# Layer one of a hybrid trunk in three regions instead of two, the first with the activations as the stationary operand

## The chip, the cores and the metric

The kernel runs on one core of one Trainium2 chip. The time is device microseconds of one launch, from the first to the last instruction and what lies around them. Engines are called as in the profile: PE (matmul; PEld is its weight load), DVE, ACT, POOL, and SP, whose queue issues loads.

## The reference

Two layers over 640 tokens of width 1024, float32: 512 of one prompt and 8 streams of 16. Each layer has a token mixer and a table of experts:

```
mod = silu(c) @ w_mod + b_mod                      # six shift, scale and gate vectors of a layer
h = rmsnorm(x, ln1_w) * (1 + sc1) + sh1
z, xbc, dt, lx, ly, g_ssd, g_lru = split(h @ w_in)
y_ssd = rmsnorm(ssd_scan(silu(conv(xbc)), dt) * silu(z))
y_lru = rglru(conv(lx)) * gelu(ly)
x += g1 * ((sigmoid(g_ssd) * (y_ssd @ w_br_ssd) + sigmoid(g_lru) * (y_lru @ w_br_lru)) @ w_out)
h = rmsnorm(x, ln2_w) * (1 + sc2) + sh2
q = h @ peer_wq; top 16 of 128 keys twice per head, top 16 of their 256 sums, 8 heads
x += g2 * sum over the 128 picked experts e of  gelu(h . u[e]) * gate[e] * v[e]
```

A last rmsnorm closes the trunk. The scan and the two convolutions run along the prompt, so a tile of tokens needs the state that the tile ahead of it left. Layer two needs a token's finished x.

## The kernel before

Tokens lie in five tiles of 128; tile 4 holds the streams. Activations are kept transposed, xT and hT: channels on the partitions, tokens along the row. The program is one list, PLAN (L195, made by `plan`, L144), that every engine walks. An entry is a **pair** of picks and a few **steps** of the mixer.

- **Pairs.** Each token of a tile has 128 picks; a unit is one pick of all 128 tokens. POOL gathers it with one indirect DMA of 128 rows of 8 KB (u and v side by side) into one of eight places of `ring` (L659). DVE takes the dot product with h (L1968), ACT makes gelu, weight and a diagonal matrix (L1428 to L1438), PE adds it up with eight matmuls of 32 by 256 a pair (L1067) and frees the place. Tile s has 64 pairs; ten tiles (five of each layer) make 640 pairs. POOL runs ahead as far as the ring's eight places go.
- **Steps.** A region of the mixer is a range of tiles taken together. Its steps are numbered, and the stages lie one after another: N1 (norm), X (xbc projected, convolved), S (the scan, six steps a tile), Z, LX, LRU (with LY), M (gates and branches, merged), OUT, N2, and Q (queries, scores, picks). `bases` (L75) has where each begins.
- **Regions.** There are four. Each layer's first mixes tiles 0 to 2 and puts out tiles 0 and 1; its second mixes tiles 3 and 4 and puts out 2 to 4 (`FIRST`, `COUNT`, `CUT`). Each region reads all of its layer's weights: 90 tiles of 128 by 1024 floats (512 KB) and eight of gates (128 KB). SP loads them into four slots `wslot`, a new one when the tile four back has been used (L501).
- **A projection** (`project`, L672) takes one weight tile: eight matmuls, weights stationary, activations streaming past, so 384 or 256 columns each. The result stands with channels on the partitions.
- **Modulation.** 24 slabs of w_mod (2 MB each) come through the memory of `ring` before any gather; PE takes each in one step of region 0 (L704) and sums it in a later one (L712), by the table MOD_AT.
- **The first gather.** Step Q+12 of region 0 finishes four of tile 0's eight heads, step Q+13 spreads the picks over the partitions (SP, L592), and from Q+14 on pairs go beside steps. `window` (L156) deals a list of steps over a list of pairs, in proportion to the table SHARE (L113):

```
    first = fresh + pairs_of(1)
    window(first[:-2], steps_of(1)[:half[1]], 0, len(first) - 2)
```

Region 1 up to step Q+14 lies beside 110 pairs (48 of tile 0 and 64 of tile 1, less two). Then come 14 pairs with its last steps, 38 pairs of tile 2 with no steps, 14 with an early part of layer two's first norm (EARLY, L94), and so on; at the very end pairs stand nearly alone.

Of the kernel before, what the change touches and what calls it, by code (L numbers as in the profile page):

```python
# [38 lines left out]
FIRST, COUNT = (0, 3), (3, 2)  # L39
T0 = (0, 3 * P)  # L40
NG = (3 * P, 2 * P)
PN = (3 * P, P)
REGIONS = 2 * DEPTH
# [3 lines left out]
CUT = (2, 2)  # L47

def out_first(r):  # L50
    return CUT[r // 2] if r % 2 else 0

def out_count(r):
    return NT - CUT[r // 2] if r % 2 else CUT[r // 2]

TILE0 = [NT * (r // 2) + out_first(r) for r in range(REGIONS)]
# [16 lines left out]
def bases(g):  # L75
    b = {"N1": 0, "X": 12}
    b["S"] = b["X"] + 13
    b["Z"] = b["S"] + (19 if g == 0 else 15)
    b["LX"] = b["Z"] + 8
    b["LRU"] = b["LX"] + 9  # L80
    b["M"] = b["LRU"] + 8
    b["OUT"] = b["M"] + 33
    b["Q"] = b["OUT"] + 18
    b["END"] = b["Q"] + 22
    b["N2"], b["QE"] = b["OUT"] + 9, b["Q"] + 18
    return b
# [7 lines left out]
EARLY = 2  # L94

def norm_of(n):

    return n + (n >= 2 * EARLY)

def part(n, early):

    if n == 2 * EARLY:
        return (n, 0, 2 * P) if early else (n + 1, 2 * P, 3 * P)
    return norm_of(n), 0, P * out_count(n // 2) if n % 2 else NG[n // 2 % 2]
# [37 lines left out]
def plan():  # L144
# [68 lines left out]
def loads_in(r, i):  # L213

    return sum(each for name, count, each in (("X", 10, 1), ("Z", 8, 1), ("LX", 8, 1), ("LRU", 8, 2), ("M", 32, 1), ("OUT", 8, 1), ("Q", 16, 1))
               if 0 <= i - BASE[r][name] < count)

# [16 lines left out]
def same_group(s):  # L235

    return s % NT not in (CUT[s // NT] - 1, NT - 1)
# [7 lines left out]
def choice_at(t):  # L245

    return PAIRS * (t - 1) + {1: 30, 3: 14, 4: -20, 6: 30, 8: 16, 9: 16}.get(t, 8)
# [47 lines left out]
def build(nc, a):  # L296
    ctx = ExitStack()
    with ctx:
# [23 lines left out]
        def at(name, n, i=0):  # L322

            return n * PER[name] + i + 1
# [93 lines left out]
        class Mixing:  # L418
# [3 lines left out]
            def __init__(self, g):  # L422
                N = NG[g]
                self.N, self.PN, self.t0, self.nt, self.sample = N, PN[g], T0[g], COUNT[g], g == 1
# [16 lines left out]
                else:  # L441
                    self.xbc, self.lx = room(X_AT, 10, ROW), room(L_AT, KT, ROW)
# [16 lines left out]
        class Output:  # L459

            def __init__(self, r):
                first, n = out_first(r), out_count(r)
                N = n * P
                self.N, self.t0, self.nt, self.sample = N, first * P, n, r % 2 == 1
# [5 lines left out]
                self.mixed, self.m1 = room(S_AT, KT, N), room(S_AT + KT * ROW, N)  # L471
                self.qT = room(S_AT, 2, 2, N)
# [3 lines left out]
        G = (Mixing(0), Mixing(1))  # L476
# [1636 lines left out]
```

## Time and profile before

| what | value |
|---|---|
| median of 3 runs | 4477.21 us (4465.02 to 4480.32) |
| the profiled execution | 4474.27 us, span 4472.5 us |
| PE busy | 3195.3 us (71%) |
| DVE busy | 2828.3 us (63%) |
| ACT busy | 1497.2 us (33%) |
| DMA, mean over the span | 360 GB/s, 1610.96 MB |
| granted clock of PE, mean | 0.803 |

### The profile page before, as it was taken

The page shows a single profiled execution, that of the slowest core. Times are in us where ns is not written, and L with a number is a line of the kernel's source. Part 1 is how long each engine was busy: PE and PEld are TensorE (multiplying, and loading weights), DVE is VectorE, ACT ScalarE, POOL GpSimd, SP SyncE. Part 2 cuts the span into 40 slices and gives each one's busy share as a digit, 9 for nine tenths or more (in the row PEclk, how much of TensorE's full clock was granted, in tenths as well). Part 3 has the DMA queues.
Part 4 walks back from the last instruction along what each step waited for, and adds up shares of the span by engine and source line. Part 5 has one row for each costly group of instructions (what it writes and reads, how often), then busy time and mean ns, then how long its engine had stood idle before and what let it go on. Part 6 is the DMA issues. An engine that isn't in the chain of part 4 may idle for free.

```text
span 4472.5 us, 62170 instructions
## 1 busy us (share of the span) xinstructions
PE 3195.3 (71%) x22770; PEld 1896.7 (42%) x22770; DVE 2828.3 (63%) x6601; ACT 1497.2 (33%) x4707; POOL 1455.9 (33%) x1298
## 2 busy tenths in 40 slices
PE   7899956888997644498988758879987444444443
PEld 4456844565554322254566535555544221111111
DVE  2422177875457977776754697875459885585554
ACT  2215114436223222444632325364232222232222
POOL 0000013322443344344433333323432444444342
PEclk9999977899998755599999878889998655555555
DMA  8343459999999999999999999989999899999997
GB/s 322 138 156 124 130 223 360 352 362 357 401 418 372 364 388 419 404 373 402 416 418 417 416 386 368 380 336 403 416 407 355 350 421 419 421 419 420 421 421 331
DMA packets 285244, 1610.96 MB, mean 360 GB/s; under 512 B 61786, under 2 KB 66704, under 8 KB 117900
## 3 DMA queue, kind: packets, MB, share of 16 engines
q0 software_dynamic: 184320, 1342.26, 73.5%
q1 hardware_dynamic: 80656, 256.81, 15.4%
q10 hardware_dynamic: 19964, 7.91, 0.6%
q8 instruction: 181, 2.97, 0.3%
q14 instruction: 123, 1.01, 0.1%
HBM read 1597.63 MB, written 7.91 MB: 359 GB/s over the span
## 4 chain that ended last, share of the span: by engine, by line
DMA 25%; PE 24%; DVE 20%; ACT 7%; issue 4%; POOL 2%; ACTq 0%; DVEq 0%; POOLq 0%; SPq 0%
DMA ring<-in_peer_uv,units 24%; PE psum L672 16%; DVE ring L1968 8%; PE psum L1067 5%; POOL ring L659 2%; DVE both L1830 1%; ACT diag L1438 1%; PE psum L1089 1%; DVE best L1836 1%; DVE best L1829 1%; DVE places L1829 1%; DVE best L1833 1%; DVE places L1836 1%; ACT L1320 1%; DVE best L1826 1%
## 5 line engine op out<-in xcount | busy, mean ns | idle before, releaser
L659 POOL DMA_INDIRECT ring<-in_peer_uv,units x1280 | 1452.7, 1135 | 2980.5 <-PE psum L1067 2135.7
L1968 DVE SCALAR_TENSOR_TENSOR ring<-ring,hrow 128x1024 f32<-128x1024 f32 x1280 | 1538.9, 1223 | 869.6 <-DMA ring<-in_peer_uv,units 811.7
L1067 PE MATMUL psum<-ring,diag 128*32 128x256 f32 x10240 | 922.5, 493 | 1021.2 <-ACT diag L1438 1020.9
L672 PE MATMUL psum<-hT,wslot 128*128 128x384 f32 (+1 forms) x4224 | 1249.6, 452 | 10.7 <-ACT hT L1153 3.1
L672 PEld LDWEIGHTS psum<-hT,wslot 128*128 128x128 f32 x4224 | 820.3, 198 | 418.5 <-issue 88.6
L1067 PEld LDWEIGHTS psum<-ring,diag 128*32 128x32 f32 x10240 | 327.5, 131 | 1547.3 <-ACT diag L1438 1207.7
L1428 ACT ACTIVATE gel<-hid 128x2 f32<-128x2 f32 x640 | 129.2, 202 | 1768.1 <-DVE ring L1968 1753.2
L672 PE MATMUL psum<-region,wslot 128*128 128x256 f32 (+1 forms) x1536 | 442.4, 442 | 4.7 <-ACT region L1326 3.6
L672 PEld LDWEIGHTS psum<-region,wslot 128*128 128x128 f32 x1536 | 290.7, 193 | 140.6 <-issue 26.0
L1438 ACT ACTIVATE diag<-pick,wgt 128x32 f32<-128x32 f32 x1280 | 331.7, 306 | 0.0
L1432 ACT ACTIVATE wgt<-gel,units 128x1 f32<-128x1 f32 x1280 | 307.3, 287 | 20.9
L1089 PE MATMUL psum<-ident,hT 128*32 128x128 f32 x3584 | 170.9, 352 | 123.0 <-ACT hrow L1457 115.6
L1089 PEld LDWEIGHTS psum<-ident,hT 128*32 128x32 f32 x3584 | 140.1, 144 | 168.8 <-issue 133.6
L1585 DVE SCALAR_TENSOR_TENSOR region<-region,vec 128x384 f32<-128x384 f32 (+1 forms) x144 | 81.0, 563 | 161.5 <-ACT region L1201 158.8
L1339 ACT ACTIVATE region<-psum 128x256 f32<-128x256 f32 (+1 forms) x64 | 27.8, 434 | 312.7 <-PE psum L672 312.7
L1968 DVE DVE_READ_ACCUMULATOR ring<-ring,hrow 128x1 f32 x1280 | 105.1, 82 | 0.0
L1428 ACT ACT_TABLE_LOAD x64 | 82.1, 1283 | 1.1
L1801 DVE SCALAR_TENSOR_TENSOR region<-region,psum 128x256 f32<-128x256 f32 (+1 forms) x32 | 15.6, 486 | 99.7 <-PE psum L672 99.7
L1725 DVE SCALAR_TENSOR_TENSOR region<-region,psum 128x384 f32<-128x384 f32 (+1 forms) x32 | 15.5, 486 | 90.8 <-ACT region L1283 90.8
L704 PE MATMUL psum<-ring,cT 128*32 128x512 f32 x384 | 47.9, 618 | 31.5 <-DMA ring<-in_w_modt 16.1
L1795 DVE SCALAR_TENSOR_TENSOR region<-region,psum 128x256 f32<-128x256 f32 (+1 forms) x32 | 15.6, 486 | 86.2 <-PE psum L672 49.5
L1162 ACT ACTIVATE region<-psum 128x512 f32<-128x512 f32 x24 | 14.3, 597 | 153.9 <-PE psum L712 141.8
(247 smaller groups left out, 2815.8 us busy)
## 6 DMA issues: line engine op xcount, KB each, us to landing
wslot<-in_w_tiles SPq DMA_DIRECT2D x360, 512.0 KB, 7.6
ring<-in_w_modt SPq DMA_DIRECT2D x24, 2048.0 KB, 9.1
ring<-in_peer_uv,units POOLq DMA_INDIRECT x1280, 14.1
wslot<-in_w_gate SPq DMA_DIRECT2D x32, 128.0 KB
region<-in_states_t SPq DMA_DIRECT2D x16, 256.0 KB, 10.9
region<-in_states_n SPq DMA_DIRECT2D x16, 256.0 KB, 11.3
out_new_ssd_sample<-region ACTq DMA_DIRECT2D x16, 256.0 KB, 17.5
xT<-in_x_t SPq DMA_DIRECT2D x1, 2560.0 KB, 9.4
```

Of the source, the lines that this page charges most:

```text
L659: pool.indirect_dma_start(ring[:, n, :], None, table, bass.IndirectOffsetOnAxis(ap=units[:, s % 2, block, 0, quad:quad + 1].bitcast(U32), ...
L672: last = pe.matmul(out, wslot[:, n % SLOTS, k * P:(k + 1) * P], src(k), start=k == 0, stop=k == KT - 1)
L704: last = pe.matmul(bank(5)[32 * q:32 * q + 32, :], cT[:, 2 * q + kk, :], w, start=kk == 0, stop=kk == 1)
L1067: last = pe.matmul(psum[c * BLOCK:(c + 1) * BLOCK, block % 2, block // 2 * 256:(block // 2 + 1) * 256], diag[:, n, :], ring[:, n, D + c * ...
L1089: last = pe.matmul(out[c * BLOCK:(c + 1) * BLOCK, :], v, ident[:], start=True, stop=True)
L1428: act.activation(gel[:, v], hid[:, v], ACT.Gelu_apprx_tanh).then_inc(E["gelu"], 1)
L1432: act.activation(wgt[:, c:c + 1], gel[:, c:c + 1], ACT.Copy, scale=units[:, s % 2, block, 1, quad + u:quad + u + 1])\
L1438: act.activation(diag[:, pick % RING, :], pick32[:], ACT.Copy, scale=wgt[:, pick % 16:pick % 16 + 1])\
L1585: st(dve.scalar_tensor_tensor(y, x[:, k:k + NY], w(k), y, ALU.mult, ALU.add))
L1829: st(dve.max_index(places[:, i, 0:8], vals[:, i, 0:8], src[:, i, :]))
L1836: st(dve.max_index(places[:, i, 8:16], vals[:, i, 8:16], work[:, i, :]))
L1968: dve.scalar_tensor_tensor(out=ring[:, n, 0:D], in0=ring[:, n, 0:D], scalar=1.0, in1=hrow[:, e % 2, :], op0=ALU.mult, op1=ALU.mult, accum_ ...
```

## The change

Layer one has three regions: region 0 is tile 0 alone, region 1 tiles 1 and 2, region 2 tiles 3 and 4. Each puts out the tiles that it mixes. Layer two keeps its two regions, now numbered 3 and 4; the early part of its norm is gone. The weights of layer one are read three times.

In region 0 only, `project_rows` and `project_turned` take two weight tiles at once: h (128 by 128) is stationary and 256 weight columns stream past. The result has tokens on the partitions. ACT copies it to `osb` (`stage`), and PE turns each half back with a transpose into the banks that the old code read. LY stays as it was, 128 columns wide. M takes 16 such projections instead of 32 and turns back only the merged result (`mixed_rows`, then `mixed`). Modulation moves to bank 2, and its last 12 slabs to every second step of Z, LX and LRU.

```diff
-FIRST, COUNT = (0, 3), (3, 2)
-CUT = (2, 2)
+LAYER = (0, 0, 0, 1, 1)
+FIRST, COUNT = (0, 1, 3, 0, 3), (1, 2, 2, 3, 2)
+OUT_FIRST, OUT_COUNT = (0, 1, 3, 0, 2), (1, 2, 2, 2, 3)
...
-MOD_AT = {**{c: c for c in range(4)}, **{BASE[0]["X"] + c: 4 + c for c in range(8)}, **{BASE[0]["Z"] + c: 12 + c for c in range(12)}}
+MOD_AT = {**{c: c for c in range(4)}, **{BASE[0]["X"] + c: 4 + c for c in range(8)},
+          **{BASE[0][name] + 2 * c: 4 * n + c for n, name in ((3, "Z"), (4, "LX"), (5, "LRU")) for c in range(4)}}
...
-    first = fresh + pairs_of(1)
-    window(first[:-2], steps_of(1)[:half[1]], 0, len(first) - 2)
-    window(first[-2:] + pairs_of(2)[:12], steps_of(1)[half[1]:], 0, 12)
-    window(pairs_of(2)[12:50], [], 0, 1)
-    window(pairs_of(2)[50:], [(EARLY, i - BASE[EARLY]["X"]) for i in range(BASE[EARLY]["X"])], 1, 13)
-    window(pairs_of(3, 4)[:124], steps_of(2)[:half[2]], 9, 124)
-    window(pairs_of(3, 4)[124:] + pairs_of(5)[:12], steps_of(2)[half[2]:], 0, 14)
+    window(fresh[:-2], steps_of(1)[:half[1]], 0, len(fresh) - 2)
+    window(fresh[-2:] + pairs_of(1)[:12], steps_of(1)[half[1]:], 0, 12)
+    free = pairs_of(1, 2)[12:]
+    window(free[:-2], steps_of(2)[:half[2]], 0, len(free) - 2)
+    window(free[-2:] + pairs_of(3)[:12], steps_of(2)[half[2]:], 0, 12)
+    free = pairs_of(3, 4)[12:]
+    window(free[:-4], steps_of(3)[:half[3]], 0, len(free) - 4)
+    window(free[-4:] + pairs_of(5)[:12], steps_of(3)[half[3]:], 0, 14)
...
+                def project_rows(n, src, out):
+
+                    ready(n)
+                    ready(n + 1)
+                    for k in range(KT):
+                        last = pe.matmul(out.rearrange("p (t c) -> p t c", t=2), src(k), wslot[:, n % SLOTS:n % SLOTS + 2, k * P:(k + 1) * P],
+                                         start=k == 0, stop=k == KT - 1)
+                    last.then_inc(projected, 2)
+
+                def project_turned(name, i, src, free):
+
+                    count = 16 if name == "Q" else 10 if name == "X" else 8
+                    for first in (0, 2) if i == 0 else (i + 2,):
+                        if first < count:
+                            project_rows(POS[0, name] + first, src, bank((TURNED[name] + first) // 2 % 2)[:, 0:2 * P])
+                    n = (TURNED[name] + i) // 2
+                    for half in range(2):
+                        pe.wait_ge(*free(i + half))
+                        pe.wait_ge(S["staged"], n + 1)
+                        pe.transpose(bank(3 + half)[:, 0:P], osb[:, n % 2, half * P:(half + 1) * P], ident[:]).then_inc(S["row_turned"], 1)
...
+                def stage(name, i):
+
+                    n = (TURNED[name] + i) // 2
+                    act.wait_ge(projected, POS[0, name] + i + 2)
+                    if n >= 2:
+                        act.wait_ge(S["row_turned"], 2 * n - 2)
+                    act.activation(osb[:, n % 2, :], bank(n % 2)[:, 0:2 * P], ACT.Copy).then_inc(S["staged"], 1)
...
-                            best_keys(s + 1, j, score(j, 1))
+                            if lay.nt > 1:
+                                best_keys(s + 1, j, score(j, 1))
```

The rows below are PE's order of instructions in stage Q of region 0, before. L672 is a projection, L1010 the scores of a head, L1067 a pair's matmuls.

```order
L672 MATMUL psum<-hT,wslot 128x256 x32
L1010 MATMUL psum<-kT,region 128x128 x4
L672 MATMUL psum<-hT,wslot 128x256 x16
L1010 MATMUL psum<-kT,region 128x128 x4
...
L1067 MATMUL psum<-ring,diag 32x256 x8
L672 MATMUL psum<-hT,wslot 128x256 x8
```

The same place of the change. L678 is a projection of two weight tiles, L692 turns results back, L1057 are the scores.

```order
L678 MATMUL psum<-wslot,hT 128x256 x16
L692 MATMUL psum<-ident,osb 128x128 x2
L678 MATMUL psum<-wslot,hT 128x256 x8
L692 MATMUL psum<-ident,osb 128x128 x2
L1057 MATMUL psum<-kT,region 128x128 x2
L678 MATMUL psum<-wslot,hT 128x256 x8
L692 MATMUL psum<-ident,osb 128x128 x2
```

A head's two weight tiles cost 8 matmuls instead of 16, plus two transposes, and the scores are of one tile instead of two.

Stage M of region 1 on PE, before: projections of 384 columns, and a pair behind each.

```order
L672 MATMUL psum<-hT,wslot 128x384 x8
L1067 MATMUL psum<-ring,diag 32x256 x8
L672 MATMUL psum<-region,wslot 128x384 x8
L1067 MATMUL psum<-ring,diag 32x256 x8
L672 MATMUL psum<-hT,wslot 128x384 x8
L1067 MATMUL psum<-ring,diag 32x256 x8
```

The same stage of the change (L670 is `project`, L1114 the pair's matmuls):

```order
L670 MATMUL psum<-region,wslot 128x256 x8
L1114 MATMUL psum<-ring,diag 32x256 x8
L670 MATMUL psum<-hT,wslot 128x256 x8
L670 MATMUL psum<-region,wslot 128x256 x8
L1114 MATMUL psum<-ring,diag 32x256 x8
L670 MATMUL psum<-hT,wslot 128x256 x8
L670 MATMUL psum<-region,wslot 128x256 x8
L670 MATMUL psum<-hT,wslot 128x256 x8
L1114 MATMUL psum<-ring,diag 32x256 x8
```

The projections are narrower, and a pair stands after every second or third of them.

## Rows read from the trace of the kernel before

**Rows 1.** The page: GB/s in 40 equal slices, and the total of the DMAs.
```profile
GB/s 322 138 156 124 130 223 360 352 362 357 401 418 372 364 388 419 404 373 402 416 418 417 416 386 368 380 336 403 416 407 355 350 421 419 421 419 420 421 421 331
DMA packets 285244, 1610.96 MB, mean 360 GB/s; under 512 B 61786, under 2 KB 66704, under 8 KB 117900
```

**Rows 2.** Instructions on the tile `units`: the gathers, and what POOL waited for.
```profile
L659 POOL DMA_INDIRECT ring<-in_peer_uv,units x1280: 934/941/3058, 622.7 to 4436.2; - x183
...
L592 SPq DMA_DIRECT2D units<-picked x224: 507/596/1313, 610.3 to 4039.0; - x112
...
  PE psum L1067: 2135.7, 605
  DMA units<-picked: 639.2, 3
```

**Rows 3.** The page's DMA queues: packets, MB, share of 16 engines; q0 holds the gathers.
```profile
q0 software_dynamic: 184320, 1342.26, 73.5%
```

**Rows 4.** Region 0's X; S; Z, LX; LRU; M; OUT; Q (us; busy; PEclk, DMA, GB/s).
```profile
54.30:136.00 81.70, 76.86 (x345) 41.50 (x346) 25.54 (x63) 20.50 (x45) 0.00 (x0) 0.97 0.71 265
136.00:196.40 60.40, 49.75 (x336) 26.26 (x334) 42.71 (x49) 13.62 (x26) 0.00 (x0) 0.89 0.03 10
196.40:328.50 132.10, 122.72 (x549) 68.42 (x546) 31.09 (x63) 24.03 (x51) 0.00 (x0) 0.99 0.49 184
328.50:384.80 56.30, 53.13 (x162) 29.83 (x160) 24.91 (x48) 50.08 (x65) 0.00 (x0) 1.00 0.31 94
384.80:503.10 118.30, 113.66 (x512) 98.96 (x512) 15.98 (x35) 16.37 (x28) 0.00 (x0) 0.97 0.46 147
503.10:545.40 42.30, 34.94 (x208) 30.10 (x208) 8.82 (x18) 9.07 (x18) 0.00 (x0) 0.91 0.35 112
545.40:622.70 77.30, 55.62 (x276) 48.78 (x272) 52.69 (x240) 8.77 (x19) 0.00 (x0) 0.88 0.31 92
```

**Rows 5.** Windows of the time with gathers, cut in four.
```profile
622.70:1600.00 977.30, 759.95 (x5400) 457.99 (x5400) 687.88 (x1771) 352.86 (x1131) 344.38 (x296) 0.85 0.94 372
1600.00:2616.00 1016.00, 750.70 (x5596) 452.36 (x5597) 701.59 (x1478) 391.54 (x1207) 405.90 (x345) 0.83 1.00 407
2616.00:3600.00 984.00, 767.46 (x5578) 458.67 (x5578) 711.40 (x1810) 361.41 (x1170) 354.35 (x308) 0.86 0.95 380
3600.00:4472.50 872.50, 380.36 (x3664) 164.31 (x3664) 514.05 (x990) 232.92 (x923) 348.04 (x333) 0.55 0.99 409
```

**Rows 6.** Windows: from the first gather to region 1's stage M, and that stage.
```profile
622.70:1063.10 440.40, 316.76 (x2565) 216.22 (x2565) 334.16 (x797) 203.31 (x608) 142.12 (x127) 0.80 0.93 358
1063.10:1278.60 215.50, 215.50 (x1283) 118.26 (x1279) 99.43 (x183) 60.92 (x214) 82.30 (x67) 0.99 1.00 403
```

**Rows 7.** Timeline of PE in the first norm: start, us, operation, count.
```profile
25.59 0.96 PE L712 MATMUL psum<-pick,region 128*128 128x9 f32 x8
27.30 1.92 PE L704 MATMUL psum<-ring,cT 128*32 128x512 f32 x16 [0.75 <-ACT region L1162]
...
44.05 10.40 PE L717 MATMUL psum<-wdt,hT 128*128 128x16 f32 x48 [5.80 <-ACT hT L1153]
```

**Rows 8.** Tile `wslot`, 380 to 503 us: weight loads.
```profile
DMA to landing us min/median/max: 3.4/3.6/3.7
```

**Rows 9.** Timeline of DVE in stage Q of region 0: keys of two tiles, then sums.
```profile
561.55 0.50 DVE L1826 MAX8 best<-psum 128x8 f32<-128x128 f32 x2 [21.46 <-PE psum L1010]
...
564.56 0.50 DVE L1826 MAX8 best<-psum 128x8 f32<-128x128 f32 x2
...
570.79 0.50 DVE L1826 MAX8 best<-psum 128x8 f32<-128x128 f32 x2
```

**Rows 10.** The page's costliest groups: busy, mean ns, idle before and releaser.
```profile
L1968 DVE SCALAR_TENSOR_TENSOR ring<-ring,hrow 128x1024 f32<-128x1024 f32 x1280 | 1538.9, 1223 | 869.6 <-DMA ring<-in_peer_uv,units 811.7
...
L1968 DVE DVE_READ_ACCUMULATOR ring<-ring,hrow 128x1 f32 x1280 | 105.1, 82 | 0.0
```

**Rows 11.** Groups by form in region 1's stage M, at a granted clock of 0.99.
```profile
L1067 PE MATMUL psum<-ring,diag 128*32 128x256 f32 x548 | 36.4, 385 | 0.0
```

More of the change, by code:

```diff
@@ L235, in same_group @@
 def same_group(s):
-    return s % NT not in (CUT[s // NT] - 1, NT - 1)
+    return s + 1 < TILES_E and s + 1 not in TILE0
 def within(s):
@@ L572, in weights @@
                             yield load(tile(l, TLY + j))
+                            if r == 0 and j == 1:
+                                mod_chunk(23)
                             yield load(a["w_gate"].rearrange("l k p c -> p (l k) c")[:, l * KT + j, :], 2 * P)
[L574 removed]
+                        for j in range(8 if r else 4):
                             for first in (TGS, TBS, TGL, TBL):
[L576 to L577 removed]
+                                for m in (j,) if r else (2 * j, 2 * j + 1):
+                                    yield load(tile(l, first + m))
+                        if r in OPENS:
                             keys(l)
@@ L703, in modulation @@
                             w = mod_slab[:, c % 4, (2 * q + kk) * 512:(2 * q + kk + 1) * 512]
-                            last = pe.matmul(bank(5)[32 * q:32 * q + 32, :], cT[:, 2 * q + kk, :], w, start=kk == 0, stop=kk == 1)
+                            last = pe.matmul(bank(2)[32 * q:32 * q + 32, :], cT[:, 2 * q + kk, :], w, start=kk == 0, stop=kk == 1)
                     last.then_inc(S["mod_main"], 1)
@@ L1128, in _, with norm @@
             def _(act):
-                def norm(n, i, squares, mean, early=False):
+                def norm(n, i, squares, mean):
                     r = n // 2
-                    lay, l = of_norm(n), r // 2
-                    m, lo, hi = part(n, early)
+                    lay, l = of_norm(n), LAYER[r]
+                    m, lo, hi = n, 0, lay.N
                     x = lambda k: xT[:, k, lay.t0 + lo:lay.t0 + hi]
@@ L1174, in fill @@
                     if not lay.sample:
+                        if not lay.opens:
+                            act.activation(x[:, 0:HIST], carry[:, j, :], ACT.Copy)
                         act.activation(x[:, HIST:lay.pad], o[:, 0:lay.N], ACT.Copy).then_inc(S["xfill"], 1)
@@ L1272, in ssd_stage @@
                 def ssd_stage(r, i):
-                    for u in range(COUNT[r % 2]):
+                    for u in range(COUNT[r]):
                         ssd_tile(r, u, i - 6 * u)
                 def z_stage(r, i):
-                    lay = G[r % 2]
+                    lay = G[r]
+                    if r == 0 and 0 <= i < 8 and i % 2 == 0:
+                        stage("Z", i)
                     if 1 <= i < 9:
                         j = i - 1
-                        act.wait_ge(projected, POS[r, "Z"] + j + 1)
+                        act.wait_ge(*landed(r, "Z", j))
                         if j >= 2:
@@ L1531, in softplus_out, with norm @@
                     settle()
-                def norm(n, i, mean, early=False):
+                def norm(n, i, mean):
                     r = n // 2
-                    lay, l = of_norm(n), r // 2
-                    m, lo, hi = part(n, early)
+                    lay, l = of_norm(n), LAYER[r]
+                    m, lo, hi = n, 0, lay.N
                     rs = lay.rs[:, 0:hi - lo]
@@ L1740, in lx_stage @@
                 def lx_stage(r, i):
-                    lay = G[r % 2]
-                    if i == 0 and not lay.sample:
+                    lay = G[r]
+                    if i == 0 and lay.opens:
                         dve.memset(lay.lpad[:, :, 0:HIST], 0.0).then_inc(S["zeroed"], 1)
@@ L1764, in lru_stage @@
                             st(dve.memset(a0, 0.0))
+                            settle()
+                        elif not lay.opens:
+                            st(dve.scalar_tensor_tensor(X[:, 0:1], A[:, 0:1], hlast[:, k:k + 1], X[:, 0:1], ALU.mult, ALU.add))
                             settle()
```

365 lines of the change are left out of this document (198 added, 167 removed).

## The prediction

> **What bounds the kernel now.** I read four views. The page's rate by slices comes first [rows 1]: from slice 6 on the DMA engines move 330 to 421 GB/s, and the best slices stop at 421, so that is the full rate here. In slices 1 to 5 it is 124 to 223. The instructions on `units` say why [rows 2]: the first gather starts at 622.7 us, the last at 4436.2, and before the first POOL sat 639.2 us waiting for picks (for all three such waits together). The gathers are 1342.26 MB of 1610.96 [rows 1, 3], so a pair is 2.10 MB, 4.98 us at the full rate. The windows then cut the time with gathers in four [rows 5]. At 421 GB/s their bytes (1508 MB) would need 3582 us; they take 3850. So there are three quantities: a **lead-in** of 622.7 us, **bytes** behind it worth 3582 us, and 268 us **lost** where engines don't give the ring's places back fast enough, by window 114, 34, 96 and 25. They add up to the span, 4472.5 (executed in 4474.27, 3 us under the median of 4477.21). The change shortens the first, adds to the second, and my forecast hangs on what it does to the third.
>
> **The lead-in, stage by stage** [rows 4].
> - Start and norm, 54.3 us now. The matmuls of dt, 10.40 us for three tiles [rows 7], fall to 3.5, and scaling and root are a third as wide; modulation's pace stays. 42.
> - X, 81.7 now. A modulation slab costs PE 1.92 and 0.96 and 0.75 of waiting for ACT's copy [rows 7]: 3.6. A projection of 256 columns costs 118.3 / 32 = 3.7 in M now, of which PE is busy 113.66 / 32 = 3.5. For every two steps the change has one such, two transposes (about 1), and two slabs: 11.7, so 58 for five. Its bytes, 8 slabs and 10 tiles (22 MB), need 52 at the full rate. I take 60.
> - S, 60.4 for three tiles with the end of X: 22 for one.
> - Z, LX and LRU, 132.1 and 56.3 now. Z and LX: 8 double steps of 3.5 + 1 + 3.6 = 8.1 us, 65, with the drain of the convolution 69. LRU: ACT bounds it, busy 50.08 of 56.3 us at 384 columns [rows 4], and its table loads don't shrink with the columns: 50 at 128. Together 119.
> - M, 118.3 now. 16 projections need 56 on PE, but both slots come free together and the next pair of tiles lands late: one tile takes 3.6 us from issue [rows 8], two about 4.9, and (4.9 + 0.3 + 3.5) / 2 = 4.3 us each, 69, plus 5 for turning back the last.
> - OUT and norm, 42.3 now: 4 x 4.3, turning, a narrower norm: 30.
> - Q to the first gather, 77.3. Until the first scores 16 now (545.4 to 561.55), 15 then. DVE picks for two tiles now: keys of a tile 3.0 us, sums 3.2 [rows 9], from 561.55 to the spread's first DMA at 610.3 [rows 2]: 48.7, of which 8 x 3.0 and 4 x 3.2 leave 12 for look-ups. With one tile: 12 + 12.8 + 12 = 37. Spreading stays at 12. 64.
>
> Sum 411, against 622.7: **-212 us**. Bounds: 380 (the pair of slots costs nothing, 3.5 per projection, and X runs at its bytes), 470 (each double step waits for its chain through ACT, which no row shows).
>
> **The bytes.** One more reading of layer one: 90 x 0.524 + 8 x 0.131 = 48.2 MB, **+115 us** at 421. The loads go in SP's queue beside gathers that saturate it wherever nothing is lost; where time is lost they are free, so the bound below is +80. The Trainium skill (DMA: Bandwidth & Descriptors, the specification table) states a limit of about 358 GB/s per core for HBM; by that the term would be 135. The trace disagrees, with 421 in its slices, and the row decides.
>
> **Region 1.** It now has only tile 0 beside it: 16 pairs in region 0's last steps and 46 up to its own step Q+14. Those are 130 MB, with its weights 178: 424 us at the full rate. What do its engines need?
> - From first gather to stage M: now 440.4 us with 127 gathers [rows 6]. Then some 38 pairs, 51 gathers fewer; each holds DVE 1.223 + 0.082 us [rows 10], which takes off 67. The streams' share of the scan and four searches less of keys take off 24. 350.
> - M: the same shapes as region 0's M now, 118.3 [rows 4], and 13 pairs. A pair costs PE (215.5 - 118.3 x 384/256) / 34 = 1.1 us, where 548 matmuls are 34 pairs [rows 6, 11]. 133.
> - OUT and norm: 42.3 and 5 pairs at DVE's 2.6: 55.
> - Q: 77.3 and 8 pairs at 2.6, less what the ring still holds while picks are spread: 90.
>
> Sum 628, so 204 us are lost. Before, this region lay beside 126 pairs and, with its own tail, lost 114. This is the step that I find decisive: **the mixer's chain needs some 630 us whatever lies beside it, and one tile of gathers isn't enough to fill it.**
>
> **Region 2** lies beside 114 pairs of tiles 1 and 2. It has region 1's old mix (tiles 3 and 4) and a narrower output. M, 31 pairs beside 118.3 us of projections, is bound by bytes. Ahead of M the old loss of about 65 (358 GB/s over 440 us [rows 6]) shrinks to 50 with denser pairs; OUT and Q lose 25, region 1's last steps 5. Lost: 80. Regions 1 and 2 together 284 against 114: **+170**. Both ends: +90 if a pair's DVE and PE time falls into waits that the chain has anyway, +230 if both regions pay fully.
>
> **Layer two.** Its regions keep their tiles and their numbers of pairs. Only the old 38 pairs with no steps and the early norm are gone, so three tiles' norm and region 3 lie beside 112 pairs in a row. Now that stretch loses 34 [rows 5]; I add 12, between 0 and 30. Its second region (96) and the end (25) stay. The added picks (tile 1 is now gathered in two halves) cost a few turns of PE, under cover of DVE: nothing.
>
> **Sum:** 4474 - 212 + 115 + 170 + 12 = 4559, so **4560 us**.
>
> **Rivals.**
> - *The lead-in wins* (faster). What decides is whether a pair lengthens the chain of region 1. DVE is busy 334.16 us of the 440.40 from 622.7 to 1063.1, 76% [rows 6], and every fourth microsecond could take part of a pair. If the chain of two tiles without pairs is what region 0 shows and pairs cost only half: 560 instead of 628, region 2 loses 50, and the lead-in is 390: 4474 - 233 + 115 + (136 + 50 - 114) + 0 = 4428. It decides from a region 1 of about 560 us on. Against it: in M, PE is busy for all of 215.5 us [rows 6], with no gap to fall into.
> - *Break-even*: lead-in 400 and region 1 at 570, region 2 at 65: 4474 - 223 + 115 + 97 + 5 = 4468.
> - *The clock* (slower still). Where PE waits in bursts its clock falls: 0.89 in S and 0.55 from 3600 on [rows 4, 5], and a matmul takes twice as long at the lower level, 1.2 GHz. Region 0's M is dense today (0.97); the change has it wait for two tiles after each 3.5 us of work. At half clock a projection takes 7.0 instead of the period of 4.3 in M, +43, and some +100 over X to LRU; half of that is +75: 4635. The Trainium skill (TensorE: Matmul & The Clock Gate, on HAM oscillation) tells of a thin matmul that waits for DMA between bursts and drops its clock every time; by it the lead-in would take this rival's time.
> - *It does not do what it says*: if weights as the moving side ran no faster than 128 columns did, region 0 would pay two tiles' matmuls, up to 7.0 us instead of 3.5 on each of 41 projections; partly under loads and slabs, about +90: 4650. The same 256-column form at 3.7 in M [rows 4] speaks against it.
>
> **How the numbers follow.** The forecast (4485 to 4625) has 0.66, the winning lead-in 0.17, break-even 0.07, the clock or slow streaming 0.10. A difference of 0.3%, 13 us, is about what a measurement can tell. Faster 0.17, same 0.08, slower 0.75. The range takes in most of the winning case and the clock: 4440 to 4645.
>
> **What would show it.** Right: a first gather at 380 to 440 us; in M of region 0 a projection every 4 to 4.5 us; 48 MB more; GB/s of some 250 to 320 in the stretch from the first gather to region 1's picks, against 358 and 403 now; POOL waiting for `units` again at the start of tile 1. Wrong: a region 1 under 570 us, or a first gather past 470, or a stretch that loses more in layer two.

## The result, and the profile after

| what | before | after |
|---|---|---|
| median | 4476.92 us (4 runs on the same chip) | 4566.57 us (4560.4 to 4572.11, 4 runs) |
| ratio to before | | 1.0205, 95% interval 1.0182 to 1.0228 |
| span of the profiled execution | 4472.5 us | 4564.5 us |
| first gather | 622.7 us | 415.2 us |
| DMA | 1610.96 MB, 360 GB/s | 1659.40 MB, 364 GB/s |
| PE, DVE busy | 3195.3, 2828.3 us | 3247.1, 2859.6 us |

The change makes the kernel 2.05% slower. The forecast was 4560 us.

The page of the changed kernel, GB/s in 40 equal slices; it answers to [rows 1]:

```profile
GB/s 386 239 206 225 350 259 285 341 232 356 349 370 417 419 418 409 350 340 302 378 399 418 416 381 383 385 347 375 417 419 371 325 422 419 421 420 420 421 421 333
```

Counting the slices from one, gathers start in slice 4 now instead of slice 6. But slices 5 to 9, which is region 1, stay between 232 and 350, and slices 17 to 19, in layer two, between 302 and 350. The full rate is 421 to 422, as before.

The instructions on `units` (rows of [rows 2], after):

```profile
L657 POOL DMA_INDIRECT ring<-in_peer_uv,units x1280: 932/937/3047, 415.2 to 4528.1; - x183
...
  PE psum L1114: 2405.1, 604
  DMA units<-picked: 471.7, 5
```

The first gather is 207.5 us earlier and the last 91.9 us later. The wait for picks comes five times instead of three. Of its 471.7 us, 411.3 lie ahead of the first gather; the other four waits make 60.4. The longest of them, 33.2 us, lies between 985 and 1025 us: tile 1's picks aren't ready when tile 0's last gather has gone.

Windows of the changed kernel's time with gathers: region 1, region 2, layer two's first region with region 2's tail, its second, and the end. They are cut where a tile's first gather starts. The first window of [rows 5] ends earlier, at 1600 and not at 1826.3, where tile 3's first gather came; the 226.3 us between ran at 420 GB/s and lost next to nothing, so what is lost can be compared: the first two against the first window of [rows 5], the rest against the other three.

```profile
415.20:1020.30 605.10, 484.59 (x3262) 364.69 (x3262) 347.10 (x860) 225.48 (x611) 145.54 (x128) 0.88 0.80 301
1020.30:1861.10 840.80, 629.68 (x4960) 438.78 (x4964) 578.50 (x1395) 324.80 (x1040) 291.28 (x256) 0.85 0.97 387
1861.10:2708.80 847.70, 679.62 (x4777) 428.30 (x4770) 588.46 (x1332) 333.39 (x957) 304.76 (x257) 0.89 0.94 376
2708.80:3685.00 976.20, 758.24 (x5528) 454.41 (x5530) 707.68 (x1798) 359.76 (x1163) 352.18 (x305) 0.86 0.95 379
3685.00:4564.50 879.50, 386.98 (x3720) 167.24 (x3712) 516.67 (x996) 233.88 (x928) 349.27 (x336) 0.55 0.99 409
```

What a window loses is its length times (1 - rate / 421):

| window | lost before | forecast | lost after |
|---|---|---|---|
| regions 1 and 2 | 114 | 204 + 80 | 172 + 68 |
| layer two, first region | 34 | 46 | **91** |
| layer two, second region | 96 | 96 | 97 |
| the end | 25 | 25 | 25 |

So from before to after: lead-in -207.5, bytes +115 (48.4 MB at 421), regions 1 and 2 +126, layer two +57 +1. That is +91.5, and the span grew by 92.0.

Region 0 by stage, after (start; X and S; Z and LX; LRU; M; OUT; Q), against [rows 4]:

```profile
0.00:44.80 44.80, 22.38 (x129) 13.80 (x129) 7.67 (x39) 12.37 (x27) 3.19 (x18) 0.86 0.97 402
44.80:128.30 83.50, 69.22 (x403) 41.47 (x403) 30.83 (x84) 21.32 (x62) 0.00 (x0) 0.83 0.79 314
128.30:205.60 77.30, 64.13 (x357) 44.52 (x353) 17.72 (x61) 18.58 (x58) 0.00 (x0) 0.85 0.81 309
205.60:250.80 45.20, 35.38 (x244) 26.70 (x241) 12.55 (x49) 42.08 (x66) 0.00 (x0) 0.84 0.42 141
250.80:325.50 74.70, 61.10 (x265) 49.45 (x265) 8.21 (x24) 13.33 (x24) 0.00 (x0) 0.98 0.64 220
325.50:353.40 27.90, 20.76 (x153) 17.84 (x153) 5.39 (x18) 8.58 (x22) 0.00 (x0) 0.88 0.52 180
353.40:415.20 61.80, 35.05 (x170) 29.72 (x166) 38.77 (x160) 8.77 (x26) 0.00 (x0) 0.83 0.37 123
```

Forecast 42, 82, 69, 50, 74, 30 and 64. The timeline of PE in stage M shows the pace that the sum rested on:

```profile
265.45 3.69 PE L678 MATMUL psum<-wslot,region 128*128 128x256 f32 x16 [0.55 <-DMA wslot<-in_w_tiles]
269.95 3.69 PE L678 MATMUL psum<-wslot,hT 128*128 128x256 f32 x16 [0.81 <-DMA wslot<-in_w_tiles]
275.47 3.69 PE L678 MATMUL psum<-wslot,region 128*128 128x256 f32 x16 [1.82 <-DMA wslot<-in_w_tiles]
279.00 0.38 PE L984 MATMUL psum<-ident,region 128*128 128x128 f32 x2
```

A projection starts every 4.5 us on average (4.3 forecast), with 3.7 us of work and a wait for the pair of tiles. In Z and LX the same wait stands beside the slabs, where the sum had none:

```profile
139.31 3.69 PE L678 MATMUL psum<-wslot,hT 128*128 128x256 f32 x16 [1.02 <-DMA wslot<-in_w_tiles]
...
148.95 6.72 PE L678 MATMUL psum<-wslot,hT 128*128 128x256 f32 x16 [2.86 <-DMA wslot<-in_w_tiles]
...
170.42 6.23 PE L678 MATMUL psum<-wslot,hT 128*128 128x256 f32 x16 [3.93 <-DMA wslot<-in_w_tiles]
...
190.63 6.36 PE L678 MATMUL psum<-wslot,hT 128*128 128x256 f32 x16 [4.15 <-DMA wslot<-in_w_tiles]
```

The 16 matmuls behind the wait of 1.02 us take 3.69 us, as in M. Behind the three longer waits they take 6.2 to 6.7, which is near half speed. In these two stages the four waits make 12.0 us and the slower projections 8.2.

Region 1's windows (to stage M; M; OUT; Q to tile 1's first gather), where 350, 133, 55 and 90 were forecast:

```profile
415.20:743.00 327.80, 243.10 (x1736) 171.79 (x1736) 210.16 (x457) 158.41 (x410) 93.91 (x81) 0.83 0.83 316
743.00:882.20 139.20, 132.78 (x822) 106.54 (x818) 43.94 (x90) 31.87 (x99) 27.27 (x27) 0.98 0.84 309
882.20:928.70 46.50, 38.96 (x275) 31.33 (x275) 23.30 (x44) 16.65 (x46) 10.29 (x10) 0.94 0.91 354
928.70:1020.30 91.60, 69.74 (x434) 55.02 (x434) 69.70 (x271) 18.56 (x57) 14.08 (x12) 0.85 0.58 208
```

### The profile page after: what moved, and what is told of

It is laid out like the page before. It is cut to its first block, busy times and chain, and to the rows that moved or that the text cites. A ratio compares the mean times of both kernels' runs of the same rounds, so it can differ in the third digit from the quotient of the medians.

```text
span 4564.5 us, 65380 instructions
## 1 busy us (share of the span) xinstructions
PE 3247.1 (71%) x23932; PEld 2076.9 (46%) x23932; DVE 2859.6 (63%) x6811; ACT 1602.3 (35%) x4982; POOL 1446.2 (32%) x1298
## 2 busy tenths in 40 slices
DMA packets 301163, 1659.40 MB, mean 364 GB/s; under 512 B 65146, under 2 KB 71088, under 8 KB 133804
## 4 chain that ended last, share of the span: by engine, by line
DMA 29%; PE 29%; DVE 24%; ACT 10%; issue 5%; POOL 2%; SPq 1%; ACTq 0%; DVEq 0%; POOLq 0%
DMA ring<-in_peer_uv,units 26%; PE psum L670 17%; DVE ring L2042 9%; PE psum L1114 5%; PE psum L678 2%; POOL ring L657 2%; DMA wslot<-in_w_tiles 2%; DVE both L1905 1%; PE psum L1136 1%; ACT diag L1509 1%; ACT L1381 1%; ACT L1387 1%; ACT L1371 1%; DVE best L1911 1%; DVE best L1904 1%
## 5 line engine op out<-in xcount | busy, mean ns | idle before, releaser
L1114 PE MATMUL psum<-ring,diag 128*32 128x256 f32 x10240 | 897.7, 482 | 969.4 <-ACT diag L1509 935.9
L670 PE MATMUL psum<-hT,wslot 128*128 128x256 f32 (+2 forms) x4352 | 1163.4, 424 | 19.9 <-ACT region L1387 7.3
L670 PEld LDWEIGHTS psum<-hT,wslot 128*128 128x128 f32 x4352 | 845.0, 201 | 330.1 <-issue 93.6
L1114 PEld LDWEIGHTS psum<-ring,diag 128*32 128x32 f32 x10240 | 319.5, 128 | 1465.1 <-ACT diag L1509 1107.4
L670 PE MATMUL psum<-region,wslot 128*128 128x256 f32 (+1 forms) x1536 | 400.0, 414 | 3.9 <-ACT region L1387 2.6
L670 PEld LDWEIGHTS psum<-region,wslot 128*128 128x128 f32 x1536 | 289.2, 192 | 104.1 <-issue 25.6
L1656 DVE SCALAR_TENSOR_TENSOR region<-region,vec 128x280 f32<-128x280 f32 (+3 forms) x180 | 89.0, 494 | 166.2 <-ACT region L1256 162.4
L678 PE MATMUL psum<-wslot,hT 128*128 128x256 f32 x464 | 119.7, 418 | 16.2 <-DMA wslot<-in_w_tiles 15.1
L678 PEld LDWEIGHTS psum<-wslot,hT 128*128 128x128 f32 x464 | 96.1, 212 | 41.2 <-issue 25.4
L1876 DVE SCALAR_TENSOR_TENSOR region<-region,psum 128x256 f32<-128x256 f32 (+1 forms) x36 | 16.1, 448 | 97.8 <-PE psum L670 64.5
L1796 DVE SCALAR_TENSOR_TENSOR region<-region,psum 128x256 f32<-128x256 f32 (+2 forms) x40 | 16.8, 420 | 90.3 <-ACT region L1342 89.6
```

The lines of the kernel that those rows point to most:

```text
L670: last = pe.matmul(out, wslot[:, n % SLOTS, k * P:(k + 1) * P], src(k), start=k == 0, stop=k == KT - 1)
L678: last = pe.matmul(out.rearrange("p (t c) -> p t c", t=2), src(k), wslot[:, n % SLOTS:n % SLOTS + 2, k * P:(k + 1) * P], start=k == 0, sto ...
L1114: last = pe.matmul(psum[c * BLOCK:(c + 1) * BLOCK, block % 2, block // 2 * 256:(block // 2 + 1) * 256], diag[:, n, :], ring[:, n, D + c * ...
L1656: st(dve.scalar_tensor_tensor(y, x[:, k:k + NY], w(k), y, ALU.mult, ALU.add))
```

## The experiments

**The theory**, A: region 1 takes as long as its own chain of steps and the pairs laid between them, whatever its bytes; one tile of gathers is too few to fill it, and what the short lead-in gains is lost there and in the bytes of the third reading. **The rivals**: B, region 1 is slow because its weights and gathers share the queues; C, the turned form in region 0 is what goes wrong. And one item was open from the ledger: where layer two's 57 us come from.

In the first four, the diff is against the changed kernel.

**light1: region 1's bytes taken away.** Its 90 loads of 512 KB bring 64 KB each. The projections use what else lies in the slot, so the values and the picks from tile 1 on are others; number, size and order of gathers, steps and pairs stay.

```diff
+                def load_of(r, src):
+                    return load(src[:, 0:P], P) if r == 1 else load(src)
...
-                            yield load(tile(l, TX + j))
+                            yield load_of(r, tile(l, TX + j))
```

> Region 1's 90 weight tiles are loaded at 128 of their 1024 columns (41.3 MB less; the rest of a slot is left from region 0, so the values of layer one from tile 1 on are others). Theory A (region 1 is bound by the mixer's chain across the engines, so its weight bytes are free there): tile 1's first gather comes at 1000 to 1020 us against 1020.3, and the total falls by 0 to 30 us from the change's 4566. Rival B (the third reading of the weights costs its bytes wherever it happens): the total falls by 41.3 MB / 421 GB/s = 98 us, to about 4468, and tile 1's first gather comes at about 925.

Measured: 4567.67 us, ratio to before 1.0213 (1.0193 to 1.0234), and region 1 in one window:

```profile
415.70:1021.20 605.50, 484.88 (x3262) 365.11 (x3262) 346.43 (x860) 225.58 (x611) 144.90 (x128) 0.87 0.63 234
```

605.5 us against 605.1, at 234 GB/s instead of 301. In region 1 the third reading costs nothing, and B falls: 41.3 MB less, and no microsecond gained.

**light2: the same for region 2** (`r == 2`).

> The same cut in region 2's loads (41.3 MB less). Theory A (region 2 stands beside 126 pairs and is bound by bytes in M and OUT, by the chain ahead of M and in Q): only the stages at 419 GB/s gain. M, OUT and the norm (270 us at 419 GB/s now, 40 of the 90 tiles, 18 MB) gain up to 44 us until PE and DVE bound them; the rest gains some 10. Total 4566 - 30 to -55, about 4520. Rival B: -98 us, 4468.

Measured: 4506.24 us, ratio 1.0066 (1.0049 to 1.0084), 60 us under the changed kernel; at 421 GB/s the bytes are worth 98. That is a little more than the 30 to 55 expected, and far from B's 98. The window of region 2:

```profile
1023.00:1801.90 778.90, 615.00 (x4943) 431.16 (x4944) 574.79 (x1390) 326.78 (x1040) 292.78 (x256) 0.87 0.94 365
```

So some 60% of the price of its weights is real in region 2, and the rest falls into time in which its engines bound it anyway. It is the case between region 1 and the end.

**unturned: region 0 with weights stationary again**, one tile of 128 columns streaming past; regions, plan and modulation's table stay.

```diff
+TURN = False
...
-                    if r == 0:
+                    if TURN and r == 0:
...
-                        if r:
+                        if r or not TURN:
```

> Region 0 goes back to weights stationary and 128 activation columns streaming; the three regions, the plan and the modulation table stay. Theory: a weight tile then costs its 16 weight loads of 0.2 us, 3.2 us, so M goes from 74.7 to 32 x 3.3 = 106, OUT gains 8 to 10 us more, Z and LX 10 to 15, X is held by slabs and bytes and stays, Q is held by DVE and stays. First gather at 415 + 55 = 470 (455 to 485), total 4566 + 55 = about 4620. Rival (weight loads hide behind matmuls, so a tile costs 8 x 2 x 0.107 = 1.7 us and turning is mere overhead): first gather at 400 to 415, total unchanged or lower.

Measured: 4520.78 us, ratio 1.0098 (1.0079 to 1.0118). The first gather comes at 365.0 us, 50 earlier than with turning, and the median is 46 lower. The expectation was wrong. Its rival was right in the reason, and the gather came earlier still than its 400 to 415 us. PE's timeline in region 0's M says why:

```profile
265.37 1.95 PE L671 MATMUL psum<-hT,wslot 128*128 128x128 f32 x16
267.16 1.95 PE L671 MATMUL psum<-region,wslot 128*128 128x128 f32 x16
```

A weight tile of 128 columns costs 1.79 us from start to start, two of them 3.58. The turned projection of two tiles costs 3.53 from its start to the next instruction's (275.47 to 279.00 above; the 3.69 is the length of the record, which is 1.95 for the 1.79 here). So the activations as the stationary side save PE next to nothing, and the transposes, ACT's copy, the wait for two slots at once and, behind the longer waits, the slower clock come on top. The windows of X; Z with LX; and M show where:

```profile
43.10:94.00 50.90, 43.87 (x345) 29.71 (x345) 15.39 (x63) 15.17 (x46) 0.00 (x0) 0.94 1.01 424
...
115.80:170.90 55.10, 53.27 (x468) 41.46 (x465) 17.88 (x62) 18.13 (x51) 0.00 (x0) 1.00 1.00 407
...
215.70:281.90 66.20, 61.32 (x512) 60.67 (x513) 10.08 (x36) 13.24 (x28) 0.00 (x0) 0.92 0.76 253
```

Z and LX take 55.1 instead of 77.3 us, X and S together 72.7 instead of 83.5, M 66.2 instead of 74.7, Q 57.1 instead of 61.8. X, and Z with LX, now run at 424 and 407 GB/s, so their slabs and weights can hardly come faster. C is true of 46 us. It doesn't explain the loss: with C's part gone, the kernel is still 1% slower than before.

**late_sums: the sums of tiles 2 and 4 start 16 pairs later.**

```diff
-    return PAIRS * (t - 1) + {2: 14, 4: 14, 6: 30, 8: 16, 9: 16}[t]
+    return PAIRS * (t - 1) + {2: 30, 4: 30, 6: 30, 8: 16, 9: 16}[t]
```

> The sums, look-ups and puts of tiles 2 and 4 (8 x 3.2 + 4 x 5.8 = 49 us of DVE each) start at pair 30 of the tile before, not at pair 14, so they leave stage S of regions 2 and 3 for Z and LX. Theory (region 3 loses more than before because tile 4's sums used to lie beside pairs without steps and now meet stage S, where DVE is busy 97 of 113 us): S of region 3 falls from 113 to 95 us, Z and LX of both regions grow by less; total -8 to -25 us. Rival (S is longer because the norm went into the same window, or DVE's work costs the same wherever it lies): total within 5 us.

Measured: 4553.29 us (4545.05 to 4559.37), ratio 1.018 (1.0162 to 1.0198), 13 less, with every run under the changed kernel's lowest. Windows of region 2, of layer two's first region, and of S in it:

```profile
1016.10:1846.20 830.10, 620.76 (x4946) 432.10 (x4947) 576.68 (x1392) 323.65 (x1039) 297.63 (x256) 0.86 0.98 392
1846.20:2690.80 844.60, 682.09 (x4785) 431.13 (x4784) 589.27 (x1335) 333.70 (x957) 304.85 (x257) 0.89 0.94 377
2028.60:2133.80 105.20, 75.36 (x711) 41.37 (x710) 95.91 (x168) 55.60 (x128) 46.81 (x33) 0.84 0.82 322
```

Region 2 gained 11 us (840.8 to 830.1), layer two's region 3. In it S takes 105.2 us instead of 113, where 95 was expected. The sums left X, but four of them, with four look-ups, lie in S at either place; the rest went on to Z. So for layer two this settled little. The last experiment takes it up.

The next four ran on another chip, so between them and the first four the ratios compare better than the times.

**alone: region 1 with no pairs between its steps**, and tile 0's 48 pairs behind them.

```diff
-    window(fresh[:-2], steps_of(1)[:half[1]], 0, len(fresh) - 2)
+    for step in steps_of(1)[:half[1]]:
+        out.append((None, [step]))
+    window(fresh[:-2], [], 0, 1)
```

> Region 1's steps up to Q+14 stand alone, and tile 0's last 48 pairs follow them without steps; nothing is left out. Theory A (a pair lengthens the mixer's chain by its own time on the engine that bounds the stage, 1.1 us in M, 2.6 us where DVE bounds): from region 1's first projection to the end of its last one before the picks, 526 to 985 us now, the stretch shortens by some 46 x 1.7 = 80 us, to about 380 us; M falls from 139 to 120 us, Q by 20. Rival B (pairs fit into waits that the chain has anyway): the stretch keeps its length within 15 us, M 135 or more. The total is some 150 to 240 us longer than 4566 in either case, since 48 pairs then stand alone at 5 us each.

Measured, one execution: 4707.23 us. The windows from region 1's X to its Q, and of its M:

```profile
522.80:863.40 340.60, 312.33 (x1456) 257.46 (x1456) 114.01 (x243) 110.39 (x223) 0.00 (x0) 0.96 0.37 118
707.90:824.60 116.70, 112.68 (x513) 98.24 (x513) 15.03 (x37) 15.62 (x28) 0.00 (x0) 0.99 0.46 145
```

Bare, X to Q takes 340.6 us, moving 118 GB/s; in the changed kernel the same steps (526.0 to 928.7) take 402.7 with 38 pairs. A pair lengthens the chain by 62 / 38 = 1.6 us, in M by 22.5 / 13 = 1.7. The forecast had 2.6 outside M and 1.1 in it. Even the bare chain is long. With the 103.6 us ahead of X (419.2 to 522.8) and the 91.6 from Q to the gather in the changed kernel, it is some 536, an estimate that has pairs at both ends; region 1's bytes need 424. By this estimate no arrangement of one tile's pairs would have filled it. Of the expectation, A held (M at 116.7, not 135 or more) and B fell, though a pair cost somewhat less than A had it and the whole grew by 141 us, not by 150 to 240.

**two_one_two: tiles 0 and 1, then 2, then 3 and 4**, unturned, with region 1 beside 72 pairs.

```diff
-FIRST, COUNT = (0, 1, 3, 0, 3), (1, 2, 2, 3, 2)
+FIRST, COUNT = (0, 2, 3, 0, 3), (2, 1, 2, 3, 2)
...
+    first = fresh + pairs_of(1)
+    window(first[:72], steps_of(1)[:half[1]], 0, 72)
```

> Three regions, weights stationary everywhere, region 0 with tiles 0 and 1, region 1 with tile 2 alone, region 2 with tiles 3 and 4. Region 1 lies beside 72 pairs of tiles 0 and 1, region 2 beside the rest. Theory (what the three regions lose is region 1's chain beside too few pairs): the first gather comes at about 510 us (between 365 with one tile and 622.7 with three), regions 1 and 2 together lose 80 us instead of 242, so 4477 - 110 + 115 - 34 + 12 = 4460 (4445 to 4490). Rival (each region has a chain of some 600 us whatever its width, so that three regions always lose more than two): 4510 or more.

Measured: 4528.5 us, ratio 1.0111 (1.0096 to 1.0127). The expectation missed by 68, and by its number the rival (4510 or more) would have won. Windows: the lead-in; three of a tile's 64 pairs each; layer two's first region.

```profile
0.00:523.80 523.80, 451.27 (x2414) 351.75 (x2414) 178.45 (x541) 142.43 (x271) 3.20 (x19) 0.94 0.54 197
523.80:939.90 416.10, 266.82 (x2589) 197.78 (x2589) 293.04 (x757) 181.44 (x558) 145.00 (x128) 0.80 0.97 391
939.90:1382.20 442.30, 313.41 (x2740) 223.16 (x2741) 298.49 (x699) 160.94 (x545) 148.81 (x128) 0.82 0.98 387
1382.20:1822.90 440.70, 372.41 (x2758) 278.25 (x2756) 275.65 (x705) 175.92 (x533) 143.91 (x129) 0.93 0.98 395
1822.90:2672.20 849.30, 681.54 (x4794) 431.98 (x4795) 589.84 (x1338) 334.37 (x959) 302.64 (x257) 0.89 0.94 375
```

With two tiles to fill it the chain of region 1 does disappear: the three windows lose 30 + 36 + 27 = 93 us, where the unturned kernel's regions 1 and 2 lose 245 (611.0 us at 299 GB/s and 841.3 at 387). So the rival's reason, a chain that no number of pairs fills, is not what was at work. But 159 us of longer lead-in pay for these 152, and layer two loses its 93 here too, where the expectation had 34 + 12; that is 47 of its 68. Lead-in and loss are exchanged nearly one for one, while the third reading's bytes stay.

**two_regions: the old two regions, with the rest of the change**: modulation in bank 2 by the new table, weights stationary, no early norm. The 52 last pairs of tile 2 stand without steps.

```diff
-LAYER = (0, 0, 0, 1, 1)
+LAYER = (0, 0, 1, 1)
...
+    window(pairs_of(2)[12:], [], 0, 1)
+    window(pairs_of(3, 4)[:124], steps_of(2)[:half[2]], 9, 124)
```

> The regions of the kernel before (tiles 0 to 2, tiles 3 and 4; weights stationary, read twice), with the change's other parts: modulation in bank 2, its last 12 slabs at every second step of Z, LX and LRU, and no early norm. Theory: in LRU ACT sets the pace and PE has room, so four slabs of 3.6 us cost nothing there; region 0's first gather comes 10 to 15 us before 622.7. The missing early norm puts 12 steps more beside tiles 3 and 4 and costs 0 to 10 us. Total 4477 - 12 + 5 = 4470 (4460 to 4480). Rival (the change's slower first region of layer two comes from the missing early norm): first gather the same, total 4500 or more.

Measured: **4459.68 us** (4451.34 to 4464.71), ratio 0.9959 (0.9945 to 0.9972), the only version faster than the kernel before. The first gather is at 598.2, 24.5 us earlier. Windows of region 0's Z with LX, and of its LRU:

```profile
193.30:303.80 110.50, 110.50 (x469) 62.79 (x465) 31.80 (x60) 24.82 (x50) 0.00 (x0) 1.00 0.64 220
303.80:364.80 61.00, 61.00 (x244) 35.42 (x241) 24.33 (x51) 52.26 (x67) 0.00 (x0) 1.00 0.29 86
```

Before, they took 132.1 and 56.3 [rows 4]. Twelve slabs stood in the first twelve steps from Z on; now Z, LX and LRU have four each. Four slabs less save 21.6 us in Z and LX and cost 4.7 in LRU, where ACT is busy 52.26 us anyway; PE, busy 53.13 of 56.3 us before, fills all 61.0 now. That is 17 of the 24.5. The missing early norm costs little (from tile 3's first gather to tile 5's the kernel loses 38 us where the kernel before lost 34): the kernel is 23.4 us ahead at tile 3's first gather (1802.9 against 1826.3) and still 18.4 at tile 4's (2185.0 against 2203.4), and 14.6 at the end.

**unturned_late: unturned with late_sums.**

> Weights stationary in region 0 and the later sums of tiles 2 and 4 together. Theory (independent places): 4521 - 13 = 4508. Rival (the later sums only filled a gap that the longer lead-in made): 4520.

Measured: 4499.15 us, ratio 1.0062 (1.0047 to 1.0078), the best with three regions. The two gains add up: 46 + 13 forecasts 4508, and the sums gave 22 us here by the times and 16 by the ratios. The rival's 4520 falls.

**sums_in_scan: the open item.** In two_regions, tile 4's sums are moved from tile 2's bare pairs to where the changed kernel has them. Its diff is against two_regions.

```diff
-    return PAIRS * (t - 1) + {1: 30, 3: 14, 4: -20, 6: 30, 8: 16, 9: 16}[t]
+    return PAIRS * (t - 1) + {1: 30, 3: 14, 4: 14, 6: 30, 8: 16, 9: 16}[t]
```

> This is two_regions with one constant moved: the sums and look-ups of tile 4's picks start 14 pairs into tile 3, as in the three-region kernel, and not 20 pairs ahead of tile 3, in pairs of tile 2 that have no steps beside them. Bytes, steps and pairs stay. Theory (the extra 45 us of layer two's first stretch are DVE's: in the changed kernel DVE is busy 97.20 of 113.3 us in region 3's S against 78.90 of 87.5 before, and twelve look-ups of 2.1 us with eleven sums lie in the stretch from tile 3's first gather to the end of S against two): S of layer two's first region goes from some 87 to 105 to 115 us, the time from tile 3's first gather to tile 5's from 796 to 825 to 840 us, of which some 10 come back ahead of tile 3, and the whole from 4460 to 4480 to 4500. Rival (the extra loss comes of the shorter run of bare pairs and of region 2's last steps just ahead, not of the sums; late_sums moved them by 16 pairs and changed the stretch by 3 us): within 8 us of two_regions, S under 95 us.

Measured: 4486.39 us, ratio 1.0023 (1.0007 to 1.004). Windows from tile 3's first gather to tile 5's, and of stage S, first with the sums in the scan:

```profile
1802.90:2631.20 828.30, 670.02 (x4538) 414.14 (x4530) 556.01 (x1172) 324.68 (x945) 284.74 (x257) 0.88 0.96 386
1963.00:2079.60 116.60, 80.69 (x654) 41.35 (x650) 111.33 (x207) 55.55 (x133) 41.97 (x34) 0.77 0.77 301
```

and in two_regions:

```profile
1802.90:2598.70 795.80, 653.79 (x4538) 405.69 (x4530) 525.13 (x1076) 325.13 (x945) 301.68 (x257) 0.90 0.98 401
1959.00:2046.50 87.50, 65.99 (x667) 33.90 (x666) 79.62 (x115) 56.02 (x132) 50.62 (x33) 0.94 0.97 393
```

DVE's 31 us of extra work in the stretch (556.01 less 525.13) become 32.5 us of time, 29 of them in S, where DVE is busy 111.33 of 116.6 us: it bounds that stage. Nothing came back earlier, where some 10 us were expected: tile 3's first gather is at 1802.9 in both, although DVE has 28.5 us less to do before it (835.32 against 863.87 from the first gather on). Beside the bare pairs the sums were free. One constant is worth 27 us (4486.39 less 4459.68), by the ratios 29. The rival falls.

The same two stages, in the kernel before and in the changed one (region 2's tail with the norm; X; S):

```profile
1826.00:1910.00 84.00, 48.26 (x423) 28.88 (x415) 51.43 (x114) 30.25 (x104) 31.33 (x30) 0.52 0.94 380
1910.00:1972.00 62.00, 62.00 (x304) 33.36 (x304) 44.30 (x88) 27.36 (x82) 18.11 (x17) 1.00 0.91 361
1972.00:2059.50 87.50, 65.65 (x657) 33.80 (x650) 78.90 (x114) 57.94 (x133) 54.58 (x34) 0.94 0.99 398
```

```profile
1861.00:1972.70 111.70, 58.76 (x530) 35.09 (x522) 93.07 (x268) 40.48 (x123) 43.92 (x37) 0.69 0.88 349
1972.70:2039.00 66.30, 63.87 (x356) 35.23 (x352) 55.76 (x122) 27.04 (x80) 18.36 (x18) 0.99 0.92 347
2039.00:2152.30 113.30, 81.08 (x712) 44.06 (x710) 97.20 (x178) 55.70 (x128) 45.45 (x33) 0.77 0.80 303
```

S loses 32 us instead of 5, the stretch ahead of X 19 instead of 8. In two_regions the sums cost 31 us of loss (69 against 38). If they cost as much beside three regions, which no run shows by itself, they explain 31 of layer two's extra 57 us, and the missing early norm some 4. A candidate for the rest is the searches of region 2's last steps, which lie ahead of X now and lay in tile 2's pairs before. No run takes these alone, so some 22 us stay open.

## Why the prediction was right

The time, 4566.57, is 7 us from 4560, and the deciding step held: region 1's chain isn't filled by one tile of gathers. But the sum came out closer than its terms, and that is luck.

- **Lead-in**, 411 forecast, 415.2 measured. Five stages are within 3 us. Z and LX took 77.3 for 69: a double step takes 9.7 us and not 8.1, because PE waits for the second tile of a pair there too (12.0 us in four waits), which the sum had only in M, and because three projections behind these waits ran at about half speed (8.2 us); the granted clock was 0.85 where it had been 0.99. LRU took 45.2 for 50.
- **Bytes**, +48.2 MB forecast, +48.4 measured, priced at 115 us. In the account above that is what they take at the full rate. But taking them away doesn't give that back: light1 shows that in region 1 they cost nothing, light2 that in region 2 41.3 MB cost 60 us. The prediction's remark that loads are free where time is lost holds more strongly than its lower bound of 80 had it: the two runs give 60 together.
- **Region 1**, 628 forecast, 605.1 measured. The chain is the bound, as light1 and alone show. It does not need "some 630 us whatever lies beside it": bare it is some 536, and the pairs add the rest. A pair lengthens it by 1.6 us where 2.6 was taken ahead of M, and 1.7 where 1.1 was taken in M. Lost: 172, not 204.
- **Region 2**: lost 68, not 80.
- **Layer two's first region: this step failed.** The text named "only the old 38 pairs with no steps and the early norm" as gone, and added 12 us. What it missed is a table that the excerpt of the diff leaves out: in the kernel before, `choice_at` had -20 for tile 4, which put its sums into those bare pairs. Without them most of the sums lie ahead of X, in X and in S, and in S DVE was already busy 78.90 of 87.5 us. It lost 91 us, not 46; "a stretch that loses more in layer two" had been named as a sign of being wrong, and it came.
- **The errors cancel**: 32 + 12 too much in regions 1 and 2, 45 too little in layer two, 4 too little in the lead-in.

The rivals. *The lead-in wins* needed a region 1 of 560 us; it took 605. Its reasoning was half true, as a pair cost 1.6 us and not 2.6, but even the bare chain is near 536. *Break-even* needed 570. *The clock* had its mechanism right and its size wrong. It put 43 us on M, at half speed, and some 100 on X to LRU, and took half of both. In M PE worked in bursts of 3.7 us with waits of 0.6 to 1.8 us between, and the granted clock was 0.98. In Z and LX, with waits of 2.9 to 4.2 us, three projections ran at 6.2 to 6.7 us instead of 3.7, and the granted clock was 0.85. Outside M it was 0.83 to 0.88, below before's 0.88 to 1.00. What that cost is known for Z and LX alone, 8 us, and the whole lead-in came within 5 us of its forecast, where the rival had 75 more. The rule on HAM oscillation (the Trainium skill, TensorE: Matmul & The Clock Gate) tells of a thin matmul whose wait for DMA is longer than its work and whose next burst starts slow every time. The trace agrees in part: the slow start came behind each of the three longer waits in Z and LX, although the work ahead of them was longer than the wait (6.8 us ahead of the 2.86), and it did not come in M, where the waits were 0.6 to 1.8 us. *It does not do what it says* was right in its first half and wrong in its price. Weights as the moving side are hardly faster than 128 columns of activations, 3.53 against 3.58 us for two tiles. But both cost half of what the rival feared: it took 3.5 us for a tile of 128 columns, where 1.79 was measured. None of the rows shown of before has 128 columns back to back with full weight loads; the rival's price was that of 256.

## What to carry to other kernels

Before a lead-in is shortened by handing on less work, compare what the next stage's own chain takes with what the work handed on can fill; the difference is lost again, and bytes are free only inside it. Look up which work leans on the stretches that a change removes, down to single constants: some 28 us hung on where one tile's sums lay. And before operands are exchanged for a longer moving side, measure the short one: here it was as fast per tile, and the exchange only added the way back.

## What the runs showed of the hardware

PE in region 0's M of the kernel before (two projections of 256 columns, back to back), and the weight loads of the same stage in unturned (record of one, ns, min/median/max):

```profile
422.48 3.62 PE L672 MATMUL psum<-region,wslot 128*128 128x256 f32 x16
425.94 3.62 PE L672 MATMUL psum<-hT,wslot 128*128 128x256 f32 x16
```

```profile
L671 PEld LDWEIGHTS psum<-region,wslot x249: 191/192/334, 221.8 to 280.0; 128*128 128x128 f32 x125
```

- Float32 matmuls of 128 columns, each with its own weight load of 128 by 128, start every 112 ns (1.79 us / 16 records, unturned), although the record of one such load lasts 192 ns at the median. Those of 256 columns start every 216 ns (3.46 us / 16, before). If the time is a fixed part and a part by columns, the fixed part is 2 x 112 - 216 = 8 ns, and the load can add no more than that: it was hidden. The Trainium skill (TensorE: Matmul & The Clock Gate, Part 3, "What overlaps and what doesn't") says that a weight load overlaps running matmuls only when the row group differs, though a sentence ahead of it allows a background weight buffer too. These loads fill all 128 rows, and their records are longer than the 112 ns from start to start, so they do overlap; the trace agrees with the sentence and not with the rule.
- 41.3 MB of loads less left a stretch of 605 us unchanged to 0.4 us (light1), at 234 or at 301 GB/s. Loads that don't bound cost other transfers nothing there.
